# Last layer of a two-block network: the 16 meta tokens are left out of the steps that nothing reads

**Trace summary.** The page is one execution under the profiler, slowest core; times in us unless marked ns, Lnnn a source line. Parts: engine busy times, 40 slices in busy tenths (PEclk is TensorE's granted clock), DMA queues, the critical chain, the costliest instruction groups (busy, mean ns, idle before and its releaser), DMA issues.

```text
span 2532.1 us, 35575 instructions
## 1 busy us (share of the span) xinstructions
PE 2324.7 (92%) x15008; PEld 2082.8 (82%) x15008; DVE 1673.1 (66%) x2249; ACT 1314.2 (52%) x1622; POOL 305.7 (12%) x252
## 2 busy tenths in 40 slices
PE   6789989768999999999999689898999789898999
PEld 6689989467888888887887679688999779788999
DVE  5655554448888898898887465746774465846773
ACT  4454443437776776776776443344443543444442
POOL 0200000400000000000001243330000443430000
PEclk9899999779999999999999889899999889899999
DMA  7225444026999998998998112233445311234544
GB/s 251 84 101 187 166 164 151 1 85 252 363 342 335 362 347 327 362 350 319 359 353 313 52 49 67 78 123 134 167 163 182 100 53 58 80 119 148 170 156 141
DMA packets 162373, 481.77 MB, mean 190 GB/s; under 512 B 8992, under 2 KB 102304, under 8 KB 130976
## 3 DMA queue, kind: packets, MB, share of 16 engines
q1 hardware_dynamic: 162208, 479.43, 53.4%
HBM read 478.35 MB, written 1.05 MB: 189 GB/s over the span
## 4 chain that ended last, share of the span: by engine, by line
PE 83%; DVE 9%; ACT 4%; issue 2%; POOL 1%; SPq 1%; DMA 0%; DVEq 0%; ACTq 0%; POOLq 0%
PE pb L477 81%; PE pb L485 2%; DVE TM L1812 1%; DVE rX L1806 1%; DVE W L1806 1%; DVE W L1797 1%; ACT wH L1247 1%; DVE rX L1797 0%; DVE nL L1797 0%; DVE sm L1940 0%; DVE mX L1797 0%; DVE sm L2551 0%; ACT hX L1244 0%; DVE TM L1797 0%; DVE W L2554 0%
## 5 line engine op out<-in xcount | busy, mean ns | idle before, releaser
L1797 DVE TENSOR_TENSOR ringL<-ring,wH 128x2048 fp32r<-128x2048 f32 (+1 forms) x423 | 935.1, 2213 | 369.2 <-ACT wH L1247 369.0
L1247 ACT ACTIVATE wH<-ring 128x2048 fp32r<-128x2048 f32 (+1 forms) x467 | 866.3, 1857 | 466.7 <-PE pb L477 441.2
L477 PE MATMUL pb<-nH,wH 128*128 128x272 f32 (+1 forms) x2056 | 617.8, 300 | 36.0 <-DVE nL L1797 36.0
L477 PE MATMUL pb<-nH,ringL 128*128 128x272 f32 (+1 forms) x2056 | 598.4, 291 | 0.0
L477 PE MATMUL pb<-nL,wH 128*128 128x272 f32 (+1 forms) x2056 | 597.5, 291 | 0.0
L477 PEld LDWEIGHTS pb<-nH,wH 128*128 128x128 f32 x2056 | 399.4, 194 | 48.8 <-issue 44.7
L477 PEld LDWEIGHTS pb<-nL,wH 128*128 128x128 f32 x2056 | 399.0, 194 | 2.0
L477 PEld LDWEIGHTS pb<-nH,ringL 128*128 128x128 f32 x2056 | 398.9, 194 | 0.0
L2668 POOL TENSOR_TENSOR ringL<-ring,wH 128x512 fp32r<-128x512 f32 (+1 forms) x158 | 220.7, 1424 | 1440.0 <-ACT wH L1247 1440.0
L477 PE MATMUL pb<-wH,xgH 128*128 128x512 f32 x704 | 284.5, 404 | 4.8 <-DVE ringL L1797 4.8
L477 PE MATMUL pb<-wH,xgL 128*128 128x512 f32 x704 | 280.5, 398 | 0.0
(11 more groups left out here) (276 smaller groups left out, 3342.9 us busy)
## 6 DMA issues: line engine op xcount, KB each, us to landing
ring<-w_exp_in SPq DMA_DIRECT2D x176, 1024.0 KB, 4.9
ring<-w_exp_out SPq DMA_DIRECT2D x88, 1024.0 KB, 5.0
ring<-w_up SPq DMA_DIRECT2D x44, 1024.0 KB, 4.9
ring<-w_in SPq DMA_DIRECT2D x28, 1024.0 KB, 5.0
ring<-w_ffn_in SPq DMA_DIRECT2D x22, 1024.0 KB, 4.9
ring<-w_down SPq DMA_DIRECT2D x32, 704.0 KB, 4.0
ring<-w_out SPq DMA_DIRECT2D x16, 1024.0 KB, 5.2
ring<-w_gate SPq DMA_DIRECT2D x16, 1024.0 KB, 5.4
```

The costliest lines, as they stand in the source:

```text
L477: return pe.e.matmul(out, lhsT, rhs, start=start, stop=stop, **kw)
L1247: return act.e.activation(out, x, ACT.Copy, **kw)
L1797: return dve.e.tensor_tensor(out, x, y, op)
```

**Starting point.**

| | before |
|---|---|
| time, median of 3 runs | 2533.09 us (2531.63 to 2535.53) |
| profiled execution, its own time | 2533.89 us |
| its span in the profile | 2532.1 us |
| mean granted TensorE clock | 0.953 |
| TensorE matmul busy | 2324.7 us (92%), 15008 matmuls |
| TensorE weight load busy | 2082.8 us (82%) |
| VectorE busy | 1673.1 us (66%) |
| ScalarE busy | 1314.2 us (52%) |
| GpSimd busy | 305.7 us (12%) |
| HBM read | 478.35 MB |
| chain that ended last, by engine | TensorE 83%, VectorE 9%, ScalarE 4% |

**Reference program.**

```python
def causal_dwconv(x, w):
    width = w.shape[0]
    T = x.shape[1]
    xp = jnp.pad(x, ((0, 0), (width - 1, 0), (0, 0)))
    out = xp[:, 0:T] * w[0]
    for i in range(1, width):
        out = out + xp[:, i:i + T] * w[i]
    return out

def hybrid_mixer(n, w_in, ...):
    proj = n @ w_in
    ...
    o_a = gated_deltanet(...)
    o_b = dsa_attention(...)
    gates = jax.nn.sigmoid(n @ w_gate + b_gate).reshape(Bsz, T, 2, D)
    y = gates[:, :, 0] * (o_a @ w_branch_a) + gates[:, :, 1] * (o_b @ w_branch_b)
    return y @ w_out

def conv_gated_mlp(n, w_up, conv_w, w_down):            # w_up 1024 x 5632, w_down 2816 x 1024
    gate, up = jnp.split(n @ w_up, 2, axis=-1)
    gate = causal_dwconv(gate, conv_w)                   # conv_w has 3 taps
    return (jax.nn.silu(gate) * up) @ w_down

def second_block(x, meta_tokens, ...):
    h = jnp.concatenate([meta, x], axis=1)               # 16 + 256 tokens
    for l in range(DEPTH):                               # DEPTH = 2
        n = rms_norm(h, norm_mix[l])
        h = h + hybrid_mixer(n, ...)
        n = rms_norm(h, norm_ffn[l])
        h = h + conv_gated_mlp(n, w_up[l], conv_ffn[l], w_down[l])
    return h[:, N_META:]                                 # the 16 are cut off
```

**Patch.** In the second block's last layer (L = 1) the steps behind the mixer's projections run on columns 14 to 271 instead of 0 to 271: gates, their sigmoid, branch products, gating and sum, mixed output, second norm, and the gate half of the feed-forward part's first product, whose convolution reads two tokens back. The other half of that product, what follows the convolution, and the second product run on columns 16 to 271. Layer 0 is as before. The first block calls the same functions with unchanged ranges.

```diff
+        from_token = [0, NM - 2]
+        from_out = [0, NM]
...
-            def ffn_in(f, steps, x_low, t0, t1):
+            def ffn_in(f, steps, x_low, g0, t0, t1):
...
-                                ins = mm3(bank[:, 0:n], h[:, k, c_], l[:, k, c_], nH[:, 4 * z + k, t0:t1],
-                                          nL[:, 4 * z + k, t0:t1], z == 0 and k == 0, z == 1 and k == 3)
+                                s0 = g0 if i < 2 else t0
+                                ins = mm3(bank[:, 0:t1 - s0], h[:, k, c_], l[:, k, c_], nH[:, 4 * z + k, s0:t1],
+                                          nL[:, 4 * z + k, s0:t1], z == 0 and k == 0, z == 1 and k == 3)
...
             def rms_norm(ri, h_ready):
+                t0 = from_token[1] if ri == 3 else 0
...
-                    ins = mm(bank[:, 0:T2], C("mean"), q3[:, k, :], k == 0, k == KT - 1)
+                    ins = mm(bank[:, 0:T2 - t0], C("mean"), q3[:, k, t0:T2], k == 0, k == KT - 1)
...
-                        yield from pair(c, "gate", pj.dve)
+                        yield from pair(c, "gate", pj.dve, from_token[L])
...
-                                ins = mm3(bank[:, 0:T2], h[:, kk, c_], l[:, kk, c_], nH[:, kk, :], nL[:, kk, :],
-                                          k == 0, k == 3)
+                                t0 = from_token[L]
+                                ins = mm3(bank[:, 0:T2 - t0], h[:, kk, c_], l[:, kk, c_], nH[:, kk, t0:T2],
+                                          nL[:, kk, t0:T2], k == 0, k == 3)
...
-                    run(product([2 * c, 2 * c + 1], y_, 0, T2, tail.pe, lambda key: ("mixed", L, key),
+                    run(product([2 * c, 2 * c + 1], y_, from_token[L], T2, tail.pe, lambda key: ("mixed", L, key),
...
-                ffn_in(2 + L, ffn, lambda k: rms.dve.at(("low", 2 * L + 1, k)), 0, T2)
-                ffn_out(2 + L, 0, T2, lambda g: (ffn.dve, ("h", 2 + L, g)))
+                ffn_in(2 + L, ffn, lambda k: rms.dve.at(("low", 2 * L + 1, k)), from_token[L], from_out[L], T2)
+                ffn_out(2 + L, from_out[L], T2, lambda g: (ffn.dve, ("h", 2 + L, g)))
...
             def conv_in(f):
+                g0, t0 = from_token[f - 2], from_out[f - 2]
+                n = T2 - g0
...
-                        ts(s_, bank[:, 0:T2], cw(j, 2), ALU.mult).then_inc(*ffn.dve.up())
+                        ts(s_[:, g0:T2], bank[:, 0:n], cw(j, 2), ALU.mult).then_inc(*ffn.dve.up())
```

More of the change, by code:

```diff
@@ L636, in layer_norm @@
                 ins.then_inc(*ln.pe.up(("var", li)))
-            def ffn_in(f, steps, x_low, t0, t1):
-                n = t1 - t0
+            def ffn_in(f, steps, x_low, g0, t0, t1):
                 for u in range(FT // 2):
@@ L728, in dense_experts @@
                 for e_ in range(NE):
-                    ffn_in(e_, dense, None, NM, T2)
+                    ffn_in(e_, dense, None, NM, NM, T2)
                     bk = [PB.take(pe, ("dense out", e_, i), (dense.dve, ("sum", e_, 2 * i + 1))) for i in range(4)]
@@ L865, in projections, with pair @@
                 def projections():
-                    def pair(c, what, steps):
-                        yield from product([2 * c, 2 * c + 1], n_, 0, T2, pj.pe, lambda key: (what, L, key),
+                    def pair(c, what, steps, t0=0):
+                        yield from product([2 * c, 2 * c + 1], n_, t0, T2, pj.pe, lambda key: (what, L, key),
                                            lambda key: (steps, (what, L, key)))
@@ L1205, in tensor_program @@
             layer_norm(0, lambda k: mixo.dve.at(("res", 0, k)))
-            ffn_in(0, ffn, lambda k: ln.dve.at(("low", 0, k)), NM, T2)
+            ffn_in(0, ffn, lambda k: ln.dve.at(("low", 0, k)), NM, NM, T2)
             ffn_out(0, NM, T2, lambda g: (ffn.dve, ("res", 0, g)))
@@ L1369, in conv_in @@
             def conv_in(f_):
+                t0 = from_out[f_ - 2]
                 def high_parts(u):
@@ L1373, in high_parts @@
                         act.wait_ge(*ffn.dve.at(("prod", f_, j)))
-                        copy(hH[:, j, :], dve_rows.of(("s", f_, j))).then_inc(*ffn.act.up(("h high", f_, j)))
+                        copy(hH[:, j, t0:T2], dve_rows.of(("s", f_, j))[:, t0:T2]).then_inc(
+                            *ffn.act.up(("h high", f_, j)))
                 for u in range(FT // 2):
@@ L1382, in conv_in @@
                         j = 2 * u + g
-                        s_ = dve_rows.of(("s", f_, j))
+                        s_ = dve_rows.of(("s", f_, j))[:, t0:T2]
                         act.wait_ge(*ffn.dve.at(("conv", f_, j)))
@@ L1503, in rms_norm @@
                         act.wait_ge(*ln.pe.at(("var", 3)))
-                    f(q3[:, k, :], hX[:, k, :], ACT.Square).then_inc(*rms.act.up(("square", ri, k)))
+                    f(q3[:, k, t0:T2], hX[:, k, t0:T2], ACT.Square).then_inc(*rms.act.up(("square", ri, k)))
                 act.wait_ge(*rms.pe.at(("ms", ri)))
-                f(sd, PB.of(("ms", ri))[:, 0:T2], ACT.Sqrt, bias=C("eps6")).then_inc(*rms.act.up(("sd", ri)))
+                f(sd[:, t0:T2], PB.of(("ms", ri))[:, 0:T2 - t0], ACT.Sqrt, bias=C("eps6")).then_inc(
+                    *rms.act.up(("sd", ri)))
                 for k in range(KT):
                     act.wait_ge(*rms.dve.at(("scaled", ri, k)))
-                    copy(nH[:, k, :], r3[:, k, :]).then_inc(*rms.act.up(("high", ri, k)))
+                    copy(nH[:, k, t0:T2], r3[:, k, t0:T2]).then_inc(*rms.act.up(("high", ri, k)))
             def mixer(L):
@@ L1571, in projections @@
                         act.wait_ge(*pj.dve.at(("gate", L, 8 * z + 7)))
-                        f(gate[:, 8 * z:8 * z + 8, :], gate[:, 8 * z:8 * z + 8, :], ACT.Sigmoid).then_inc(
-                            *pj.act.up(("gate", L, z)))
+                        g_ = gate[:, 8 * z:8 * z + 8, from_token[L]:T2]
+                        f(g_, g_, ACT.Sigmoid).then_inc(*pj.act.up(("gate", L, z)))
                 def col_stats(steps, name, n, src, scale, ready):
@@ L1732, in mixer @@
                     act.wait_ge(*ready)
-                    copy(nH[:, k4, :], mX[:, k4, :]).then_inc(*tail.act.up(("high", L, z)))
+                    copy(nH[:, k4, from_token[L]:T2], mX[:, k4, from_token[L]:T2]).then_inc(*tail.act.up(("high", L, z)))
                 def y_high(pr):
@@ L1737, in y_high @@
                         act.wait_ge(*tail.pool.at(("y", L, g)))
-                        copy(yH[:, g, :], gate[:, g, :]).then_inc(*tail.act.up(("y high", L, g)))
+                        copy(yH[:, g, from_token[L]:T2], gate[:, g, from_token[L]:T2]).then_inc(
+                            *tail.act.up(("y high", L, g)))
                 for pr in range(4):
@@ L2027, in low_parts @@
                         dve.wait_ge(*ffn.act.at(("h high", f, j)))
-                        rest(hL[:, j, :], dve_rows.of(("s", f, j)), hH[:, j, :]).then_inc(*ffn.dve.up(("h low", f, j)))
+                        rest(hL[:, j, t0:T2], dve_rows.of(("s", f, j))[:, t0:T2], hH[:, j, t0:T2]).then_inc(
+                            *ffn.dve.up(("h low", f, j)))
                 for u in range(FT // 2):
@@ L2038, in conv_in @@
                         dve.wait_ge(*ffn.pe.at(("in", f, u, g)))
-                        ts(s_, bank[:, 0:T2], cw(j, 2), ALU.mult).then_inc(*ffn.dve.up())
+                        ts(s_[:, g0:T2], bank[:, 0:n], cw(j, 2), ALU.mult).then_inc(*ffn.dve.up())
                         dve.wait_ge(*ffn.dve.last())
-                        stt(s_[:, 1:T2], bank[:, 0:T2 - 1], cw(j, 1), s_[:, 1:T2], ALU.mult, ALU.add).then_inc(
+                        stt(s_[:, g0 + 1:T2], bank[:, 0:n - 1], cw(j, 1), s_[:, g0 + 1:T2], ALU.mult, ALU.add).then_inc(
                             *ffn.dve.up())
                         dve.wait_ge(*ffn.dve.last())
-                        stt(s_[:, 2:T2], bank[:, 0:T2 - 2], cw(j, 0), s_[:, 2:T2], ALU.mult, ALU.add).then_inc(
+                        stt(s_[:, g0 + 2:T2], bank[:, 0:n - 2], cw(j, 0), s_[:, g0 + 2:T2], ALU.mult, ALU.add).then_inc(
                             *ffn.dve.up(("conv", f, j)))
@@ L2047, in conv_in @@
                         j = 2 * u + g
-                        s_ = dve_rows.of(("s", f, j))
+                        s_ = dve_rows.of(("s", f, j))[:, t0:T2]
                         dve.wait_ge(*ffn.act.at(("silu", f, j)))
                         dve.wait_ge(*ffn.pe.at(("in", f, u, 2 + g)))
-                        tt(s_, s_, PB.of(("ffn", f, u, 2 + g, False))[:, 0:T2], ALU.mult).then_inc(*ffn.dve.up(("prod", f, j)))
+                        tt(s_, s_, PB.of(("ffn", f, u, 2 + g, False))[:, 0:T2 - t0], ALU.mult).then_inc(
+                            *ffn.dve.up(("prod", f, j)))
                 low_parts(FT // 2 - 1)
@@ L2063, in ffn_out @@
                     else:
-                        tt(hX[:, g, :], hX[:, g, :], bank[:, 0:T2], ALU.add).then_inc(*ffn.dve.up(("h", f, g)))
+                        t0 = from_out[f - 2]
```

(30 more changed lines are left out.)

**Estimate beforehand.** TensorE, busy throughout the last layer's feed-forward part, was taken to set the end. Savings of 11.5 + 2.5 + 0.3 + 1.2 = 15.5 us gave 2517.5 us, between 2512 and 2524 us, with chance 0.94 of faster.

**After the run.** Faster: a run takes 0.54% less time than it did.

| | before | after |
|---|---|---|
| time, median of 5 runs | 2532.61 us (2530.44 to 2535.53) | 2519.88 us (2515.09 to 2523.06) |
| ratio, 95% interval | | 0.9946 (0.9932 to 0.996) |
| profiled execution / its span | 2533.89 / 2532.1 us | 2521.5 / 2519.7 us |
| matmul busy | 2324.7 us, 15008 | 2316.6 us, 15008 |
| HBM read | 478.35 MB | 478.35 MB |

The change is faster by 0.54%, 13.7 us by the ratio and 12.4 us between the two profiled spans. The number of matmuls and the bytes read are the same; only shapes changed.

The account below looks back on a forecast made before the run.

Parts of the forecast that it names:

- the sum of 15.5 us: Whole kernel: feed-forward 11.5, branch products and mixed output 2.5, norm 0.3 and gates 1.2 us saved.
- The price of a column: TensorE matmuls at clock 1.00: 123.8 ns at 272 columns, 116.3 at 256; sixteen columns worth 7.5 ns, fourteen about 6.6.
- The feed-forward part, forecast at 11.5 us: Last layer: 528 matmuls lose 14 columns (3.5 us), 528 lose 16 (4.0), 528 of the down product lose 16 (4.0).
- The down product, forecast at 4.0 us: Last layer's feed-forward part: 528 matmuls, 176 triples, lose 16 columns each, saving 4.0 us.
- The up product, forecast at 7.5 us: Last layer's feed-forward part: 528 matmuls lose 14 columns (3.5 us) and 528 lose 16 (4.0 us).
- Branch products and mixed output, forecast at 2.5 us: Last layer: 384 matmuls on TensorE's own chain lose 14 columns each, saving 2.5 us.
- The gates, counted half (1.2 us): Last layer: 384 gate matmuls worth 2.5 us, but woven with the mixer's attention where TensorE isn't always busy; half counted.
- The rival of the forecast: 1,296 matmuls reading 258 columns from column 14 stream 20 ns worse each, costing 26 us, near 2551 us; slower: chance 0.03.
- The norm's term (0.3 us): Idle time before the last layer's up product: a norm on 258 columns gives back an estimated 0.3 us.

**Why the prediction was right, and where its terms were off.**

**The main cause.** The change makes 2,352 matmuls of the last layer stream 14 or 16 columns less each, on an engine that sets the pace there. With these columns alone put back, and all other work left short, the kernel took 2534.03 us, as before the change (ratio 1.0004, 0.9987 to 1.0021). So the columns are the gain, as the forecast said; the shorter work of the other engines and the norm gave some 0.6 us of it in the traces, where the forecast had 0.3. The direction, the size (2517.5 us forecast, 2519.88 measured) and the range from 2512 to 2524 us held. That the sum of 15.5 us came so near the 13.8 us that the stages lost is in part luck: the up product, branch products and mixed output gave 3.0 us less than forecast, the other terms 1.2 us more. The times alone (10.1 to 17.2 us by the interval of the ratio) can't part the two sums.

**The price of a column was read from counts that include the edges, and it isn't one price.** The forecast read 404 matmuls of 272 columns in 50 us and 172 of 256 columns in 20 us, and took 7.5 ns for 16 columns. But a stretch also counts the matmuls that are under way at its edges. Joined stretches of the kernel before show it (length, busy time and count of TensorE's matmuls, then the other engines, clock and DMA; the single ones hold 404 and 172):

```profile
2350.00:2450.00 100.00, 100.00 (x806) 100.00 (x805) 74.11 (x100) 43.37 (x49) 0.00 (x0) 1.00 0.50 173
```

```profile
380.00:420.00 40.00, 40.00 (x342) 40.00 (x341) 18.69 (x11) 17.00 (x18) 0.00 (x0) 1.00 0.49 160
```

404 + 404 is 808, not 806, and 172 + 172 is 344, not 342: about two under way at an edge are counted on both sides. Without them the distances are 100 / 804 = 124.4 ns and 40 / 340 = 117.6 ns. Between these two stretches sixteen columns are worth 6.7 ns, 0.42 ns each: one column a cycle at 2.4 GHz. The Trainium skill, "TensorE: Matmul & The Clock Gate", Back-to-back issue gap, gives N / 2.4 + 2.5 ns for a matmul of N columns by itself at full clock, and says that a stream of matmuls with a weight load before each departs from it. These two stretches, with a weight load for each matmul, agree on the slope, and their fixed part is 11 ns (124.4 less 113.3) instead of 2.5.

Other stretches give other prices, also at clock 1.00. The same up product of layer 0, in the same execution, on the same 272 columns:

```profile
1790.00:1890.00 100.00, 100.00 (x798) 100.00 (x798) 74.57 (x103) 42.26 (x49) 0.00 (x0) 1.00 0.47 165
```

That is 100 / 796 = 125.6 ns, 1.2 ns more than in the last layer. The down product went from 66.48 to 62.41 us, 7.7 ns a matmul for 16 columns; the mixed output from 23.90 to 23.09 us, 4.2 ns for 14; the branch products with the clock held at 1.00, 6.5 ns for 14. What sets the slower or the faster pace was not tried.

**The feed-forward part, forecast at 11.5 us, gave 10.2 us.** The down product, forecast at 4.0 us, gave 4.07 (66.48 to 62.41 us). The up product, forecast at 7.5 us, gave 6.15 (134.02 to 127.87 us): this is the term that came out smaller. Its size hangs on the pace of the execution that it is compared with: with all columns put back the stage took 135.31 us, 7.4 more than after the change. At 6.7 and 5.9 ns for 16 and 14 columns the sum would also be 10.2 us, but as 6.7 and 3.5, so that it agrees by two errors that cancel. With the change made in this part alone the same stages took 127.97 and 62.41 us, with the rest within 0.3 us of before.

**Branch products and mixed output, forecast at 2.5 us, gave 0.9 us.** The mixed output gave 0.81 us. The branch products gave 0.07, since the forecast left out the clock: they start after a wait of some 5 us, at a granted clock of 0.50. (Its row for the up product's group shows 11.4 us of idle time in two places; it took both for the norm's, but the first, 5.06 us, is this wait.) By the stage's mean clock (0.92 before, 0.88 after) half clock lasted about 4.1 us before and 6.2 us after. With matmuls that nothing reads put into the wait, the clock stayed at 1.00 and the stage took 24.18 us on 272 columns (25.78 without them) and 22.94 us on 258 (25.71). So the columns gave 1.24 us, as forecast, and the low clock, which cost 1.60 us before and 2.77 after, took nearly all of it back. Whether the longer stretch at half clock is the change's own stays open: without such matmuls in the wait only one kept trace has the stage on 258 columns, and the nine stretches on 272 columns (layer 0 in six traces, the last layer in three) have mean clocks of 0.91 to 0.93. The Trainium skill, same page, Part 1: The HAM clock gate, says that the number of matmuls at the low clock varies from run to run of the same kernel; these nine vary little, and the 0.88 lies outside them.

**The gates, counted half (1.2 us), gave 2.0 us.** The forecast put 2.5 us on them if nothing hid them, and read 40.9 and 47.9 busy microseconds of 50 as a sign that the woven attention hides half. The chain of waits says otherwise. Two periods of one attention unit before (start, length, what):

```profile
2212.11 0.33 PE pb L485 x3
2212.43 3.01 PE pb L477 x20
2215.44 0.33 PE pb L485 x3
2215.77 3.02 PE pb L477 x20
```

And after:

```profile
2213.21 0.33 PE pb L487 x3
2213.53 2.94 PE pb L479 x20
2216.48 0.33 PE pb L487 x3
2216.80 2.94 PE pb L479 x20
```

The chain is on TensorE alone in both, and a period went from 3.34 to 3.27 us: 12 gate matmuls at 5.9 ns each. The idle tenths lie earlier, and in the wait before the branch products. The stretch from the gates to the first branch product got 2.24 us shorter; 0.22 of it is the wait at its end (5.06 to 4.84 us), which is VectorE's shorter work, since with the columns put back it took 4.85 us. The other 2.0 us are near the 2.27 us of 384 x 5.9 ns.

**The rival of the forecast**, that operands starting at column 14 stream worse, by 20 ns a matmul, did not show: at clock 1.00 the branch products on columns 14 to 271 took 22.94 / 192 = 119.5 ns, against 118.2 ns (62.41 / 528) for the down product on columns 16 to 271, which is two columns shorter. The norm's term (0.3 us) measured 0.42.

**What to carry to other kernels.**

- Columns that nothing reads are worth their cycles where one engine is busy throughout: price one as the difference of two distances from matmul to matmul, and take these from long stretches or from start times, since a count in a short one includes what is under way at its edges.
- A busy share under 100% doesn't say that an engine's work is hidden there. Look at whether the chain of waits ever leaves the engine in that stretch; here a period of the weave shrank by all that its twelve gate matmuls lost.
- A small gain right behind a long wait of TensorE is hard to read, because what the low clock costs after the wait can change by as much (1.2 us more here, against 1.24 us from the columns); fill the wait or compare at equal clock.
- A sum that agrees is no proof of its terms: compare stage by stage, and look whether errors cancel.

**What the runs showed of the hardware.**

- After a wait of some 5 us TensorE resumed at granted clock 0.50, and the same 192 matmuls took 25.71 us instead of 22.94 with the wait filled. These 2.8 us are more than the change took from gates, or from branch products and mixed output together.
- At granted clock 1.00 the same matmuls pass at more than one pace: the up product on 272 columns at 124.4 ns a matmul in the kernel before and at 125.5 ns with the columns put back (806 and 799 in 100 us). The stage took 134.02 and 135.31 us; 17 runs of the kernel before spread over 2523.84 to 2539.39 us. What sets the pace was not tried.
- Shorter work on another engine showed where TensorE waits for it: the wait before the branch products fell from 5.06 to 4.84 us, and to 4.85 us with TensorE's columns put back.
